# Query and key norms by tile, conditioning sums behind the last input block, and experts taken in the order of their row counts

## What was changed

Three edits in one kernel.

**Experts by count.** Experts 0 and 1 stay first, with 64 rows each. The other 30 are ranked by their number of rows on the chip; the ten largest get 64 rows, the other twenty 32. They are worked off as ten groups of one large and two small experts, which fill 128 rows of `y_pair` together, so there are 11 tiles (`TILES`) to spread instead of 16. Small experts use column strips of 32 in the array. The expert of each place and the first row of its block are read from the table `slots` into registers by SyncE and POOL; `further_turns` starts when an expert has more rows than seats. The down weights are laid out in two runs per partition.

```diff
+STATIC = 2
+GROUPS = 10
+IN_GROUP = 3
+TILES = GROUPS + 1
-UNROLL = 4
-STEPS_AHEAD = 4
+UNROLL = 2 * IN_GROUP
+STEPS_AHEAD = STATIC + UNROLL - 1
...
+def is_large(n):
+
+    return n < STATIC or (n - STATIC) % IN_GROUP == 0
...
+def group_step(n):
+
+    return ((n - STATIC) // IN_GROUP, (n - STATIC) % IN_GROUP) if n >= STATIC else (None, None)
...
+                    e = sp.value_load(slots[0:1, bass.ds(BUFFERS * t + n, 1)], min_val=0, max_val=NE - 1) if steady else n
...
-                        e = bass.ds(BUFFERS * t + n, 1)
-                        sp.dma_start(slot(i), w[l, e].rearrange("e (p k) n -> (e p) (k n)", p=P)).then_inc(slot_sem(i), 16)
+                        if k == 2:
+                            sp.dma_start(slot(i).rearrange("p (k n) -> p k n", k=2),
+                                         w[l, bass.ds(e, 1)].rearrange("e (k p) n -> (e p) k n", p=P)).then_inc(slot_sem(i), 16)
+                        else:
+                            sp.dma_start(slot(i), w[l, bass.ds(e, 1)].rearrange("e (p k) n -> (e p) (k n)", p=P)).then_inc(slot_sem(i), 16)
...
+                            else:
+                                for h in range(2):
+                                    q = ROWS * k + HALF * h
+                                    mm = pe.matmul(work[1][q:q + HALF, 0:P], teT[n % BUFFERS][:, c, 0:HALF], w[k][:, c, P * h:P * h + P],
+                                                   start=(c == 0), stop=(c == KD - 1), tile_position=(0, q))
...
-                    for j in range(2):
-                        mm = pe.transpose(bank[2][:, ROWS * j:ROWS * j + ROWS], hid[:, n % BUFFERS, j:FF:2], ident[0:ROWS, 0:ROWS])
+                    for j in range(2 if is_large(n) else 1):
+                        mm = pe.transpose(work[2][:, ROWS * j:ROWS * j + ROWS], hid[:, n % BUFFERS, P * j:P * j + P], ident[0:ROWS, 0:ROWS])
...
+                        else:
+                            for b in range(4):
+                                mm = pe.matmul(work[3][HALF * b:HALF * b + HALF, 0:256], hidT[:, n % BUFFERS, 0, HALF * j:HALF * j + HALF],
+                                               slot(i)[:, D * j + 256 * b:D * j + 256 * b + 256], start=(j == 0), stop=(j == 1),
+                                               tile_position=(0, HALF * b))
...
-                    if n >= 3:
-                        spread_out((n - 3) // 2, ((0, 1), (2, 3))[(n - 3) % 2], t)
+                    q, i = group_step(n)
+                    if i:
+                        spread_out(q, ((0, 1), (2, 3))[i - 1], t)
```

The order is made on the chip within the routing, by comparing counts (`outranks`), a trip over TensorE that sums the comparisons (`lead`), and one that gives the table (`places`); the codes of the pairs are then built from each expert's own base and seats:

```diff
+                ve.tensor_scalar(outranks[0:NE, :], key_row[0:NE, :], key_col[0:NE, 0:1], None, ALU.is_lt).then_inc(sem("counts_compared"), 1)
+                of_the_choices(m(M_RANK), R_RANK1)
+                is_filled(ve, ("lead", l))
...
+                done(ve.tensor_copy(slots[0:1, :], psum(("places", l))[0:1, 0:2 * NE]))
+                is_read(ve, ("places", l))
+                ve.nop().then_inc(sem("order_ready"), 1)
...
+                of_the_choices(code_base.unsqueeze(1).to_broadcast((P, NT, NE)), R_M1)
+                of_the_choices(capacity.unsqueeze(1).to_broadcast((P, NT, NE)), R_M2)
```

**Late conditioning sums.** One entry of the table moves the sums of the block (1, 0) behind the last input block, and their turn behind the turns of the queries' input:

```diff
-ADA_AFTER_BLOCK = {1: (0, 2), 2: (0, 3), 3: (0, 4), 4: (0, 5), 5: (1, 0)}
+ADA_AFTER_BLOCK = {1: (0, 2), 2: (0, 3), 3: (0, 4), 4: (0, 5), 6: (1, 0)}
...
                 for j in range(3):
                     turn(opened(("qanT", j)), [proj[:, t, P * j:P * j + P] for t in range(NT)])
+                ada_columns(*ADA_LATE)
```

```diff
+KEY_TILES = (1, 2, 0, 3)
...
-                for b in range(2):
-                    w = arrived("w_qb", b)[:, 0:3 * 384].rearrange("p (k n) -> p k n", k=3)
-                    for t in range(NT):
+                for t in range(NT):
+                    for b in range(2):
...
+                    def tile_normed(i, x, row, t, gain, given, ready):
+                        ve.wait_ge(sem(given), i + 1)
+                        r = small[:, row + 1, HEADS * t:HEADS * t + HEADS]
                         link(ve.reciprocal(r, r))
                         link(scaled(x, x, over(r, QK)))
-                        scaled(x, x, gain).then_inc(sem("k_normed"), 1)
+                        scaled(x[:, :, NOPE:], x[:, :, NOPE:], bc[:, gain + NOPE:gain + QK].unsqueeze(1).to_broadcast((P, HEADS, ROPE))).then_inc(sem(ready), 1)
...
+                    for t in range(NT):
+                        if t + 1 < NT:
+                            q_copied(t + 1, 0)
+                        tile_sums(t, n * t, 0, t, "q_squares", "q_sums")
+                        if t + 1 < NT:
+                            q_copied(t + 1, 1)
+                        q_normed(t)
+                    for i, t in enumerate(KEY_TILES):
+                        tile_sums(i, n * (i % NT), 2, t, "k_squares", "k_sums")
+                        tile_normed(i, k_e[:, t, :, :], 2, t, B_KN, "k_stds", "k_normed")
```

More of the change, by code:

```diff
@@ L54 @@
 BIG = 1e30
+EXPERT_BANKS_FROM = (6, 0)
 HN_BY_VECTOR = 1
@@ L289, in hybrid_trunk, with work_banks @@
         bank = [banks[:, i, :] for i in range(8)]
+        def work_banks(l):
+            return [bank[(i + EXPERT_BANKS_FROM[l]) % 8] for i in range(8)]
         ring = sb("ring", [P, RING, SLOT])
@@ L331, in hybrid_trunk @@
         row_iota = sb("row_iota", [P, 1], I32)
+        head_gains = small[:, 4, 0:2]
         further_code = lam[:, 7:8]
-        starts = sb("starts", [P, ROUNDS * NE], I32)
+        starts = sb("starts", [P, FURTHER * NE], I32)
+        slots = small[:, 7, 0:2 * NE].bitcast(I32)
+        lead_of_place = small[:, 6, 8:8 + NE]
+        row_scaled, is_sorted, static_lead = (small[:, 6, 40 + i:41 + i] for i in range(3))
         iota = starts[:, 0:NE]
+        place_iota = starts[:, NE:NE + GROUPS * IN_GROUP]
         overflow = sb("overflow", [P, DEPTH], I32)
@@ L381, in hybrid_trunk @@
         chosen_by = spread[:, 0:2 * TOK]
-        weights_at = [spread[:, 2 * TOK + i * TOK:3 * TOK + i * TOK] for i in range(BUFFERS)]
+        weights_at = [spread[:, 2 * TOK + i * TOK:3 * TOK + i * TOK] for i in (1, 0)]
         diagonals = a7[:, 0:4 * TOK].rearrange("p (a q) -> p a q", q=P)
@@ L853, in routing @@
                         product(out[:, NE * NT:2 * NE * NT], [(ones[:, :], rt[:, M_BOTH, :])], True)
+                        out = opened(("counts", l))
+                        product(out[0:NE, 0:2], [(rt[:, M_BOTH, NE * t:NE * t + NE], ones[:, 0:2]) for t in range(NT)], True)
+                out = opened(("lead", l))
+                pe.wait_ge(sem("counts_compared"), l + 1)
+                product(out[0:NE, 0:2], [(outranks[0:NE, :], ones[0:NE, 0:2])])
+                product(out[0:NE, 2:4], [(below[0:NE, 0:NE], count_col[0:NE, :])])
+                product(out[:, NE:2 * NE], [(ones[0:NE, :], outranks[0:NE, :])], True)
+                out = opened(("places", l))
+                pe.wait_ge(sem("places_compared"), l + 1)
+                for i in range(2):
+                    product(out[0:1, NE * i:NE * i + NE], [(expert_values[0:NE, i:i + 1], at_place[0:NE, :])], i == 1)
                 pe.wait_ge(sem("diagonals_ready"), l + 1)
@@ L881, in experts @@
             def experts(l):
+                work = work_banks(l)
                 base = NE * l
@@ L1570, in routing @@
                     ve.wait_ge(sem("rowsT_ready"), NE)
-                first = rt[:, M_SEL:M_SEL2 + 1, :].rearrange("p a (j e) -> p (a j) e", e=NE)
-                link(scaled(first, earlier.unsqueeze(1).to_broadcast((P, ROUNDS, NE)), over(turn_row[:, 0:ROUNDS], NE), ALU.add))
-                link(ve.tensor_scalar(starts[:, :].rearrange("p (j e) -> p j e", e=NE), first, float(PAIRS), None, ALU.min))
-                link(scaled(prefix[:, 1 - a, 16:], upto, earlier, ALU.subtract))
-                link(ve.tensor_reduce(out=rs[:, R_TURN, 0:1], in_=prefix[:, 1 - a, 16:], axis=AX.X, op=ALU.max))
@@ L1577, in routing @@
+                link(ve.tensor_scalar(overflow[:, l:l + 1], rs[:, R_TURN, 0:1], 0.0, None, ALU.is_gt))
+                link(scaled(after_base, earlier, capacity, ALU.add))
+                link(scaled(first_further, after_base.unsqueeze(1).to_broadcast((P, FURTHER, NE)), over(turn_row[:, 0:FURTHER], NE), ALU.add))
+                link(ve.tensor_scalar(starts[:, :].rearrange("p (j e) -> p j e", e=NE), first_further, float(PAIRS), None, ALU.min))
                 ve.nop().then_inc(sem("starts_ready"), 1)
-                of_the_choices(m(M_RANK), R_RANK1)
@@ new lines, in routing @@
+                turns = rs[:, R_P1:R_P2 + 1, :].rearrange("p k t -> p (k t)")
+                late = rt[:, M_WORK, 0:2 * NT * FURTHER].rearrange("p (i j) -> p i j", j=FURTHER)
+                link(scaled(beyond, ranks, beyond, ALU.subtract))
+                link(scaled(at, at, ranks, ALU.add))
+                link(scaled(late, over(beyond, FURTHER), turn_row[:, 0:FURTHER].unsqueeze(1).to_broadcast((P, 2 * NT, FURTHER)), ALU.is_ge))
+                top(turns, late, ALU.add)
+                link(scaled(ids, ids, beyond, ALU.add))
```

(7 more changed lines are left out.)

326 lines of the change are left out of this document (206 added, 120 removed).

## The computation

```python
def mla_keys(c_kv, k_rope, w_kvb, kn_g):
    kv = (c_kv @ w_kvb).reshape(b, t, MLA_HEADS, MLA_NOPE + MLA_V)
    k = rms_norm(jnp.concatenate([k_nope, k_r], axis=-1), kn_g)      # 8 heads x 96, keys
...
    q = (rms_norm(q_a, P['ev_q_norm_g'][e]) @ P['ev_w_qb'][e]).reshape(b, s, MLA_HEADS, MLA_QK)
    q = rms_norm(q, P['ev_qn_g'][e])                                 # then rotary on the last 32
...
def hier_moe(h, P, l):        # t: 384 tokens x 1024
    expert_ids = grp_idx * EXPERTS_PER_GROUP + top_i                 # two per token
    def body(acc, xs):
        wg_e, wu_e, wd_e, cw = xs                                    # 1024x256, 1024x256, 256x1024
        y = (jax.nn.silu(t @ wg_e) * (t @ wu_e)) @ wd_e
        return acc + cw[:, None].astype(t.dtype) * y, None
```

## Baseline

| | us |
|---|---|
| median of 3 runs | 1214.12 (1214.08 to 1215.33) |
| the profiled execution | 1215.41 |
| its span, first to last instruction | 1213.5 |
| TensorE busy in the span | 1103.8 (91%) |
| VectorE busy | 555.4 (46%) |
| ScalarE busy | 328.2 (27%) |
| POOL busy | 162.9 (13%) |
| moved by DMA | 301.96 MB, mean 249 GB/s |

### One profiled run, no edit

One profiled execution on the slowest core, in us unless ns is written; L12 is line 12 of the kernel. 1 busy time (PEld: TensorE's weight loads), 2 busy tenths in 40 slices (PEclk: granted clock), 3 DMA queues, 4 the chain that ended last, 5 costly groups with the idle time before them and its releaser, 6 DMA issues.

```text
span 1213.5 us, 17490 instructions
## 1 busy us (share of the span) xinstructions
PE 1103.8 (91%) x6242; PEld 686.7 (57%) x6242; DVE 555.4 (46%) x1370; ACT 328.2 (27%) x795; POOL 162.9 (13%) x192
## 2 busy tenths in 40 slices
PE   5999868999389999999989999998947999999998
PEld 3456635655255555555548888776534555555554
DVE  2089576521623545445450314784161354454545
ACT  3121253531422122121240111664042221212222
POOL 0400150000410111101010045000040111011100
PEclk8999889999689999999989999998967999999999
DMA  9999616763369999999873223100225999999992
GB/s 354 250 364 332 216 68 226 268 234 104 117 250 422 361 377 375 370 365 375 310 236 99 95 97 119 51 2 5 100 93 220 411 385 365 380 361 371 375 361 89
DMA packets 76712, 301.96 MB, mean 249 GB/s; under 512 B 5540, under 2 KB 34448, under 8 KB 52080
## 3 DMA queue, kind: packets, MB, share of 16 engines
q1 hardware_dynamic: 73392, 291.03, 64.2%
q0 software_dynamic: 2832, 8.61, 2.4%
q10 hardware_dynamic: 432, 1.57, 0.3%
HBM read 291.87 MB, written 9.32 MB: 248 GB/s over the span
## 4 chain that ended last, share of the span: by engine, by line
PE 84%; DVE 5%; ACT 3%; DMA 3%; POOL 2%; issue 2%; SPq 1%; POOLq 0%; DVEq 0%; ACTq 0%
PE banks L607 29%; PE banks L897 18%; PE banks L935 14%; PE banks L919 10%; PE banks L616 5%; PE banks L645 3%; PE banks L908 2%; DVE a L1334 1%; DMA ring<-in_ev_w_in_dram 1%; DVE rt L1334 1%; POOL sorted_rows L1904 1%; PE banks L875 1%; DMA sorted_rows<-a,idx_sorted 1%; DVE xT L1430 1%; DMA a<-sorted_rows 1%
## 5 line engine op out<-in xcount | busy, mean ns | idle before, releaser
L897 PE MATMUL banks<-ring,a 128*64 128x256 f32 x1984 | 228.2, 383 | 5.1 <-POOL a L1916 5.1
L897 PEld LDWEIGHTS banks<-ring,a 128*64 128x64 f32 x1984 | 147.1, 138 | 101.0 <-issue 39.4
L1430 DVE SCALAR_TENSOR_TENSOR xT<-banks,mod,xT 128x128 f32<-128x128 f32 (+1 forms) x512 | 172.3, 410 | 39.7 <-PE banks L935 38.8
L935 PE MATMUL banks<-a 128*128 128x384 f32 x512 | 182.3, 499 | 3.0 <-ACT a L1125 2.6
L607 PE MATMUL banks<-ring,hT 128*128 128x256 f32 (+1 forms) x720 | 154.1, 377 | 3.4 <-DMA ring<-in_ev_w_in_dram 1.9
L1334 DVE TENSOR_TENSOR a<-a,banks 64x256 f32<-64x256 f32 x64 | 27.1, 423 | 270.0 <-ACT a L1110 270.0
L607 PEld LDWEIGHTS banks<-ring,hT 128*128 128x128 f32 x720 | 135.0, 192 | 23.8 <-issue 3.5
L607 PE MATMUL banks<-hT,ring 128*128 128x384 f32 x384 | 127.9, 493 | 1.6 <-ACT hT L1077 1.6
L935 PEld LDWEIGHTS banks<-a 128*128 128x128 f32 x512 | 91.8, 189 | 61.1 <-ACT a L1125 4.3
L919 PE MATMUL banks<-ring,a 128*64 128x512 f32 x512 | 124.0, 605 | 1.7 <-issue 1.2
L1916 POOL COPY a<-a 128x512 f32 x62 | 61.9, 999 | 461.6 <-PE banks L897 418.3
(11 more groups left out here) (214 smaller groups left out, 1048.6 us busy)
## 6 DMA issues: line engine op xcount, KB each, us to landing
ring<-in_moe_w_gate_dram SPq DMA_DIRECT2D x64, 1024.0 KB, 6.4
ring<-in_moe_w_up_dram SPq DMA_DIRECT2D x64, 1024.0 KB, 8.7
ring<-in_moe_w_down_dram SPq DMA_DIRECT2D x64, 1024.0 KB, 7.2
ring<-in_ada_w_dram SPq DMA_DIRECT2D x44, 1024.0 KB, 8.1
ring<-in_od_w_qkv_dram SPq DMA_DIRECT2D x12, 1024.0 KB, 5.2
ring<-in_ev_w_in_dram SPq DMA_DIRECT2D x6, 1024.0 KB, 12.8
a<-sorted_rows SPq DMA_DIRECT2D x12, 512.0 KB, 6.4
a<-in_ada_w_dram SPq DMA_DIRECT2D x4, 1024.0 KB, 17.3
```

The lines of the kernel that those rows point to most:

```text
L897: mm = pe.matmul(bank[1][ROWS * k:ROWS * k + ROWS, 0:FF], teT[n % BUFFERS][:, c, :], w[k][:, c, :], start=(c == 0), stop=(c == KD - 1), ti ...
L935: mm = pe.matmul(bank[4 + 2 * (r % 2) + i][:, 0:TOK], y_pair[q % BUFFERS][:, P * (2 * r + i):P * (2 * r + i + 1)], weights_at[q % BUFFERS] ...
L1430: ins = ve.scalar_tensor_tensor(out=xT[:, c, a:b], in0=bank[pair + k][:, a:b], scalar=mcol(l, 5, c, j), in1=xT[:, c, a:b], op0=ALU.mult, o ...
```

## Expected

The prediction took TensorE to bound the expert stages, with the DMA floor 1.04 us per expert below. Terms -64.5 - 2.8 - 7.9 + 5.3 = -69.9 from 1214.1 gave 1144 us, range 1129 to 1162.

## On the chip

| | before | changed |
|---|---|---|
| median of 4 runs, us | 1214.51 (1214.08 to 1215.33) | 1152.48 (1150.16 to 1155.51) |
| profiled execution, its span | 1215.41, 1213.5 | 1151.86, 1150.1 |

A forecast was written before the change was run, and what follows sets the result against it.

The forecast's parts named there:

- The stages, -64.5: Both expert stages: with weight transfers setting the pace, the last spread starts 32.3 us earlier in layer 0, 32.2 in layer 1.
- The tail term of 9.4: End of each expert stage: 9.4 us from the start of expert 31's gate/up to the last spread.
- Rival (e), the clock: Expert stages: TensorE waits for weights each step, its clock falls to 1.2 GHz, 1390 us, slower than before; chance 0.03.
- The routing, +5.3: Routing of both layers: more VectorE instructions delay the codes, +4.5 and +3.8 us, less 1.5 per layer given back.
- The credit for the clock: Routing: no wait between codes and turns, so more products, such as expert 1's, at full clock; 1.5 us back per layer.
- The even mixer, -10.7: Even mixer: key turns start at 168.5 instead of 179.15, from late sums (-2.8 us) and norms by tile (-7.9).
- the late sums: Even mixer: conditioning sums moved behind the last input block, so query products start at 135.0 instead of 137.82, -2.8 us.
- the norms: Even mixer: query and key norms done by tile, not after all six query products; -7.9 us.
- (a), slower transfers: Expert stages: 4 KB runs or the long stream hold less than 400 GB/s, 1153 to 1165 us; chance 0.12.
- (b): Expert stages: already at the DMA's limit, so only the tail shrinks, 15.0 to 9.4 per layer; 1197 us, chance 0.04.
- (c): Expert stages: no DMA limit, TensorE stays dense at 5.8 us per expert; 1044 us, needing 540 GB/s; chance 0.02.
- (d): Even mixer: gains only from moving the conditioning sums; 1152 us, chance 0.05.

The follow-up runs named there:

- fewer bytes: The changed kernel with only the first half of the down weights loaded from expert 2 on, so its output is another one: 1098.98 us.
- 63 us of work added: The changed kernel with every even round of a spread's products done twice: 1162.24 us.
- The shorter tail: The changed kernel with last hidden rows turned before expert 30's down product, expert 31's in its own bank, last-spread rounds waiting for their own columns: 1145.08 us.
- the fill: The changed kernel with two unread products of 384 columns ahead of the last down product's wait and two ahead of the last spread: 1147.14 us.
- two edits that left these waits alone: The changed kernel with down weights in 8 KB runs, 1141.00 us; separately, with the codes' products moved behind the sorted rows' turns and expert 0, 1141.43 us.
- the pair of edits: The changed kernel with both 8 KB runs for down weights and the codes' products behind expert 0, without the shorter tail: 1147.49 us.
- the experts-only kernel: The changed kernel without its two front parts, late sums and norms as before, experts in the new order: 1159.45 us, ratio 0.9534.

## Review

### Why the prediction was near, and what was mis-sized

**What bounds it, and to what it would move:** right. TensorE held the stage before, the transfers do now (fewer bytes 53.5 us less, 63 us of work added for 9.8). Small gate/up 1.95 us for 1.9, down 1.07 for 0.9, the large one with its turn 3.9 for 3.73. "Most before the large expert" was wrong: over both layers the small gate/ups waited 42.5 us for the ring, in 26 waits of up to 2.5, the large ones 20.4 us in 17 waits of up to 1.9.

**The stages, -64.5:** measured 30.3 and 29.3 to the last spread, 59.6. The term of 217.2 us of transfers plus 2.0 of landing came out at 220.0 (346.61 to 566.62) and 220.9, so 0.8 and 1.7 more. The split into 423 and 400 was of the right kind and the mean right (415 forecast, 417 measured), the gap smaller than taken (about 409 for 400, 421 for 423). The tail term of 9.4 came out at 10.6 in both layers. I gave the last down product 1.0 us from the start of its turn; it came 2.0 behind that, after a wait of 1.74, as ScalarE had expert 30's four copies of y to do first. The shorter tail showed the 2.3 us in it.

**The step that failed:** the end of the sum took the last spread at its old length. It came at half clock for its first 6 us, 2.6 us more per layer, 5.2 together, the largest miss. Rival (e), the clock, was judged for the pace of the stage, where it did no harm (granted 0.91 to 0.95 in the windows, spare time took it), and not for the one place where TensorE is again what everybody waits for. The size is shown: kernels whose last spreads are at full clock have the 2.6 us per layer back in these rows. What brings the clock down there is shown in part: the fill, which only takes the waits away, gave 5.3 us back and had both spreads at full clock, but so did two edits that left these waits alone, and with two spreads profiled the fill may have been lucky. The Trainium skill (TensorE: Matmul & The Clock Gate, HAM oscillation) tells of a clock that falls at waits for data; the traces agree in part: products behind a 2.1 us wait took 3.64 for 1.95, others behind one of 1.99 took 1.96, and the clock came back within each group.

**The routing, +5.3:** measured +1.8. The delay was near the forecast (diagonals 12.5 us behind the index for 5.3 before, sorted turns 3.9 late in layer 0 and 2.9 in layer 1 for 4.5 and 3.8). The credit for the clock was put in the wrong place: expert 1's products still took 5.32 behind their wait of 2.66, but the sorted turns (1.06 for 1.98) and expert 0's products (3.67 for 5.25) came at full clock, 2.5 us per layer and not 1.5.

**The even mixer, -10.7:** 10.7 at the first scores, key turns at 167.92 for 168.5. The division was wrong: the late sums are worth 1.5 or nothing, not 2.8, since the wait of 2.25 ahead of the reciprocal in the earlier trace rows belonged to that one execution; the norms 9.2 by their own runs, not 7.9. That the two errors cancel is luck, and so in part is the agreement in one pair of traces, as the same code began its query products up to 3.6 us later in other executions.

**Sum:** +4.9 in the stages, +5.2 in the last spreads, -3.5 in the routing and 0 in the mixer are 6.6, against a miss of 6.5 (69.9 forecast, 63.4 between the two profiled executions; the medians are 1.4 closer together than these). The routing's error hid a third of the other two. Of the other rivals (a), slower transfers, was half there in kind but not in size; (b) and (c) are excluded by the rate of 417, the waits for the ring and the stages' own gain, (d) by the 9.2 of the norms. The limit of 358 GB/s that the Trainium skill gives (DMA: Bandwidth & Descriptors, Specifications) was not seen: 417 over 200 us of the stage.

**Open:** what decides between the two levels for the last spread when its waits are the same (the pair of edits against each alone, layer 0 against layer 1 of the changed kernel run again). Only profiled executions show it, two of the changed kernel and one of every other, so how often each level comes in a kernel's other executions is open too.

### What to carry to other kernels

When a stage is moved from a compute limit to a transfer limit, price its end apart: behind the last load the compute engine is the bound again, and it may come there at half clock. Filling or shortening the waits of 1.7 us ahead of it went with 5 to 7 us less here; but as other edits regained the clock with these waits in place, look at the level of the tail in several profiles before crediting any edit with it. Before a wait in one trace is priced as a gain, look whether the same rows in other executions have it: starts that differ by 3.6 us for the same code (135.98 to 139.54) make a 1.8 us gain invisible.

### What the runs showed of the hardware

A single core held 417 GB/s over more than 200 us with a third of its bytes in 4 KB runs, and 421 with all in 8 KB runs. TensorE's granted clock fell behind some of the waits of 1.6 to 2.7 us, and was 0.91 to 0.95 over the windows of the changed kernel's stages; it stood at 1.00 over 100 us of the kernel with fewer bytes (400 to 500 us), where the longest wait for the ring was 1.55 us. The clock is plain in the length of a group: 64 instructions of 128 columns take 1.95 us at 2.4 GHz and 3.64 at 1.2; for 16 of 384 columns 8.5 us mean that only the first 6 us were at the lower level, as the windows show. A kernel's time can go with it: the executions of the experts-only kernel ran from 1151.6 us (mean granted clock 0.939) to 1162.6 (0.925), though that spread is more than the 5.2 us of its two last spreads.
